# SBUF as one tensor, with ten 2 MB places for expert weights instead of eight

**Trace summary.** How to read it: one execution, slowest core, us unless ns; L and a number is a source line. 1 busy time by engine, 2 the same in 40 slices (tenths; PEclk the granted TensorE clock), 3 DMA queues, 4 the chain that set the end, 5 groups by cost and what they waited for, 6 DMA issues and landing times.

```text
span 1099.9 us, 13007 instructions
## 1 busy us (share of the span) xinstructions
PE 1034.3 (94%) x5035; PEld 430.3 (39%) x5035; DVE 314.9 (29%) x642; ACT 169.2 (15%) x377; POOL 52.6 (5%) x85
## 2 busy tenths in 40 slices
PE   6999888999999999999999999999898999999997
PEld 4686363434343434333333434333333333242432
DVE  1482552535313131312203131313131221213123
ACT  2246232111111111111010202020201102020100
POOL 5164100000000000000000000000000000000000
PEclk9999888999999999999999999999999999999999
DMA  9920657999999999999999999999999999999993
GB/s 344 286 115 17 239 221 306 381 427 428 427 428 428 428 426 429 428 429 429 429 428 429 428 428 428 426 429 428 428 428 428 429 428 429 428 429 427 426 427 139
DMA packets 33644, 421.10 MB, mean 383 GB/s; under 512 B 4962, under 2 KB 5330, under 8 KB 8894
## 3 DMA queue, kind: packets, MB, share of 16 engines
q1 hardware_dynamic: 32110, 417.69, 90.9%
q0 software_dynamic: 1264, 2.75, 0.8%
q10 hardware_dynamic: 240, 0.25, 0.1%
HBM read 419.41 MB, written 2.33 MB: 383 GB/s over the span
## 4 chain that ended last, share of the span: by engine, by line
PE 64%; DMA 31%; DVE 2%; ACT 1%; issue 1%; SPq 0%; DVEq 0%; ACTq 0%
PE ps L1647 25%; DMA ring<-in_w_gate_up_dram 25%; PE ps L1673 13%; DMA regX<-in_w_gate_up_dram 6%; PE ps L1550 5%; PE ps L1258 3%; PE ps L1235 3%; PE ps L1695 3%; PE ps L1436 2%; PE ps L1655 2%; PE ps L1261 2%; PE ps L1744 1%; PE ps L1557 1%; PE ps L1687 1%; PE ps L1337 0%
## 5 line engine op out<-in xcount | busy, mean ns | idle before, releaser
L1647 PE MATMUL ps<-ring,regA 128*64 128x512 f32 x1536 | 340.6, 594 | 26.7 <-DMA ring<-in_w_gate_up_dram 26.5
L1647 PEld LDWEIGHTS ps<-ring,regA 128*64 128x64 f32 x1536 | 107.9, 137 | 253.3 <-issue 199.5
L1673 PE MATMUL ps<-ring,regA 128*64 128x512 f32 x736 | 166.7, 602 | 2.9 <-issue 2.2
L1168 DVE TENSOR_SCALAR regA<-ps 128x512 f32<-128x512 f32 x32 | 22.1, 692 | 418.2 <-PE ps L1655 418.2
L702 ACT ACTIVATE regA<-regA 128x512 f32<-128x512 f32 x32 | 20.1, 630 | 658.7 <-DVE regA L1168 658.7
L1182 DVE COPY regA<-ps 64x512 f32<-64x512 f32 x60 | 41.3, 689 | 204.7 <-PE ps L1673 203.8
L1673 PEld LDWEIGHTS ps<-ring,regA 128*64 128x64 f32 x736 | 52.5, 138 | 103.8 <-issue 96.4
L1550 PE MATMUL ps<-regA 128*128 128x256 f32 (+1 forms) x256 | 66.2, 403 | 0.3 <-DVE regA L1054 0.3
L1647 PE MATMUL ps<-regX,regA 128*64 128x512 f32 x256 | 58.0, 595 | 4.8 <-DMA regX<-in_w_gate_up_dram 4.3
L1695 PE MATMUL ps<-regA 128*128 128x512 f32 x128 | 62.2, 607 | 0.0
L1647 PE MATMUL ps<-regA 128*64 128x512 f32 x256 | 57.6, 592 | 0.0
(11 more groups left out here) (300 smaller groups left out, 714.4 us busy)
## 6 DMA issues: line engine op xcount, KB each, us to landing
ring<-in_w_gate_up_dram SPq DMA_DIRECT2D x96, 2048.0 KB, 31.1
ring<-in_w_down_dram SPq DMA_DIRECT2D x48, 2048.0 KB, 35.5
regA<-in_w_gate_up_dram SPq DMA_DIRECT2D x16, 2048.0 KB, 30.4
regX<-in_w_gate_up_dram SPq DMA_DIRECT2D x16, 2048.0 KB, 31.0
regA<-in_w_down_dram SPq DMA_DIRECT2D x8, 2048.0 KB, 34.0
regX<-in_w_down_dram SPq DMA_DIRECT2D x7, 2048.0 KB, 35.7
regA<-in_w_in_dram SPq DMA_DIRECT2D x8, 896.0 KB, 12.0
ring<-in_w_out_dram SPq DMA_DIRECT2D x2, 1024.0 KB, 34.0
```

Source lines behind the costliest of these rows:

```text
L1168: dve.tensor_scalar(g_sb, gu[:, 0::2], LIMIT, None, ALU.min).then_inc(m_g, 1)
L1647: mm = pe.matmul(ps[64 * h:64 * h + 64, 1 + n, :], xT[:, kt, 64 * odd:64 * odd + 64], w[:, c:c + 512], start=(kt == 0), stop=False)
L1673: mm = pe.matmul(ps[64 * n:64 * n + 64, 0, :], actT[:, j, 64 * h:64 * h + 64], w[:, 1024 * j + 512 * n:1024 * j + 512 * n + 512], start=(h ...
```

**Timings so far.**

| What | Before |
|---|---|
| Time, median of three | 1103.49 us (1101.96 to 1104.14) |
| Profiled execution | 1101.82 us, of which the span is 1099.9 us |
| TensorE busy | 1034.3 us (94%) |
| VectorE busy | 314.9 us (29%) |
| ScalarE busy | 169.2 us (15%) |
| Moved by DMA | 421.10 MB, mean 383 GB/s |
| Chain that ended last | PE 64%, DMA 31% |

**Reference program.**

```python
def block(x, ...):
    h = rmsnorm(x, g_mix_norm)
    proj = einsum('bsd,de->bse', h, w_in)                 # w_in 1024 x 1792
    q, k, v, xr, yr = split(proj, ...)
    attn = window_attention(rope(norm(q)), rope(norm(k)), v, sinks)   # 8 heads of 64
    rnn = gelu(yr) * rglru(causal_conv(xr), h0)
    x = x + concat(rmsnorm(attn), rmsnorm(rnn)) @ w_out   # w_out 1024 x 1024
    return x + moe(rmsnorm(x), ...)

def expert_block(xb, e):                                  # 32 experts, top 4 of them for each row
    h = xb @ w_gate_up[e] + b_gate_up[e]                  # 1024 x 2048
    g, up = minimum(h[:, 0::2], 7), clip(h[:, 1::2], -7, 7)
    act = (up + 1) * (g * sigmoid(1.702 * g))
    return act @ w_down[e] + b_down[e]                    # 1024 x 1024, then times the gate
```

**Patch.** All of SBUF becomes one tensor: ten ring places of 2 MB, and behind them 12222 columns in which every other tile has an address (`beyond`), the experts' tiles over tiles of the early stages that are dead by then. `w_in` lies over places 6 to 9, and the tile `hT` reaches over the end of place 9. Places 6 and 7 are loaded when the input projection is done, 8 where 6 was loaded, and 9 at the end of the router's logits, where 7 was loaded one logit earlier. The loop of loads has turns of 60 pieces, five pairs. The constants come in five loads instead of two, the first expert biases and the tokens later, the down biases after the loop. Some expert tiles share memory: `act_sb` is `up_sb`, `actT` is `g_sb`, the sigmoid is written over `xg` or `xT`. The gates of the next pair are copied by two instructions instead of one.

```diff
-SLOTS = 8
+SLOTS = 10
+EARLY = 4
+ROUND = 5
...
-        ring = sb("ring", [P, 6, PIECE])
-        regA = sb("regA", [P, KT * D_IN + 5 * T + NC * (3 + NP_)])
...
+        EXTRA = 12222
+        mem = sb("mem", [P, SLOTS * PIECE + EXTRA])
+        slot = [mem[:, PIECE * s:PIECE * s + PIECE] for s in range(SLOTS)]
+        def beyond(n0, n):
+            return mem[:, SLOTS * PIECE + n0:SLOTS * PIECE + n0 + n]
...
+        w_in = mem[:, 6 * PIECE:6 * PIECE + KT * D_IN].rearrange("p (k n) -> p k n", k=KT)
+        hT_t = mem[:, SLOTS * PIECE - 2048:SLOTS * PIECE - 2048 + KT * T]
...
-            sp.dma_start(con[:, P:], a["const"][:, P:]).then_inc(s_con, 16)
+            for j in range(1, len(CONST_GROUPS)):
+                n0 = sum(GROUP_WIDTH[:j])
+                sp.dma_start(beyond(con_at[j], GROUP_WIDTH[j]), a["const"][:, n0:n0 + GROUP_WIDTH[j]]).then_inc(s_con, 16)
...
             sp.wait_ge(S["proj"], 14)
...
+            load_first(6)
+            load_first(7)
...
             sp.wait_ge(S["st_tr"], 3)
-            load_first(6)
+            load_first(8)
+            sp.wait_ge(s_kout, 16 * 7)
...
             sp.wait_ge(S["out_r"], 5)
             load_first(2)
-            sp.wait_ge(S["logit"], 2)
-            load_first(7)
-
-            with sp.Fori(0, E // 4 - 1) as u:
-                for n in range(4 * PIECES):
+            sp.wait_ge(S["logit"], NT)
+            load_first(9)
+
+            turn = ROUND * 2 * PIECES
+            with sp.Fori(0, 2) as u:
+                for n in range(turn):
                     x, j = divmod(SLOTS + n, PIECES)
-                    sp.wait_ge(m_used, u * (4 * PIECES) + (n + 1))
-                    load_piece(n % SLOTS, u * 4 + x, j)
+                    sp.wait_ge(m_used, u * turn + (n + 1))
+                    load_piece(n % SLOTS, u * (2 * ROUND) + x, j)
...
+            def put_gates(pair_cols):
+
+                dve.tensor_copy(xn_row[:, :, D + 1:WIDE], gate_cols[:, 0:2, pair_cols]).then_inc(m_oh, 1)
+                dve.tensor_copy(xnq[:, D // 4 + 1:D // 4 + 3], gate_cols[:, 2, pair_cols]).then_inc(m_oh, 1)
...
-            with pe.Fori(1, PAIRS // 2 - 1) as r:
-                pair(r * 2, r, 0, True)
-                pair(r * 2 + 1, r, 2, True)
+            for p in range(EARLY):
+                pair(p, 0, 2 * PIECES * p, True, first=(p == 0))
+            with pe.Fori(0, 2) as r:
+                for p in range(EARLY, EARLY + ROUND):
+                    pair(r * ROUND + p, r, 2 * PIECES * p, True)
```

More of the change, by code:

```diff
@@ L58 @@
 ADDS = 8
+EARLY = 4
+ROUND = 5
 PLACE = ((6, 7), (4, 5))
[L62 to L70, removed]
+CONST_GROUPS = [[("ident", 128)],
+                [("ind10", 50), ("rot", 128), ("cos", T), ("sin", T), ("mask", 256)],
+                [("diag", NS), ("mean", 1), ("valid", 1)],
+                [("selb", 2 * 64), ("slot", CAP), ("iota", E), ("tok", NT)],
+                [("tri", P), ("ones", P), ("same", P), ("trq", P)]]
+CONST_SIZES = [c for group in CONST_GROUPS for c in group]
+GROUP_WIDTH = [sum(w for _, w in group) for group in CONST_GROUPS]
 R_CONV, R_H0, R_CW, R_CB, R_BA, R_BX, R_LAM, R_GR, R_GA, N_VROWS = 0, 24, 32, 36, 37, 38, 39, 40, 41, 42
@@ L84, in sem @@
             return ctx.enter_context(nc.semaphore(name))
-        ring = sb("ring", [P, 6, PIECE])
-        regA = sb("regA", [P, KT * D_IN + 5 * T + NC * (3 + NP_)])
[L88 to L102, removed]
-        yg = xc
-        bd = sb("bd", [P, 2, NC, P])
-        vecg = sb("vecg", [P, NC * N_VROWS + 10])
+        EXTRA = 12222
+        mem = sb("mem", [P, SLOTS * PIECE + EXTRA])
@@ new lines, in hybrid_layer @@
+        ovi = sb("ovi", [1, 1 + N_OVER], I32)
+        slot = [mem[:, PIECE * s:PIECE * s + PIECE] for s in range(SLOTS)]
+        def beyond(n0, n):
+            return mem[:, SLOTS * PIECE + n0:SLOTS * PIECE + n0 + n]
+        small = beyond(64, 64)
+        smx = beyond(128, 64).rearrange("p (a b) -> p a b", a=4)
+        sink_p = beyond(202, 8)
+        sink_s = beyond(210, 1)[0:64, :]
+        gm = beyond(212, KT)
+        gateT = beyond(0, T)[0:E, :]
+        x_row = beyond(264, NT * D).rearrange("p (i n) -> p i n", i=NT)
@@ new lines, in hybrid_layer, with cc @@
+        xg = x_row[:, 2, :]
+        xq = beyond(3336, D // 4)
+        con_at = (3592, 9952, 192, 3720, 8416)
+        coff = {}
+        for at0, group in zip(con_at, CONST_GROUPS):
+            for name, width in group:
+                coff[name] = (at0, width)
+                at0 += width
+        def cc(name, p0=0, p1=P):
+            return beyond(*coff[name])[p0:p1, :]
+        ident = cc("ident")
+        w_in = mem[:, 6 * PIECE:6 * PIECE + KT * D_IN].rearrange("p (k n) -> p k n", k=KT)
@@ new lines, in hybrid_layer @@
+        hT_t = mem[:, SLOTS * PIECE - 2048:SLOTS * PIECE - 2048 + KT * T]
+        hT = hT_t.rearrange("p (k t) -> p k t", k=KT)
+        oT = hT_t[:, 1024:2080].rearrange("p (c t) -> p c t", c=NC)
+        yT = beyond(3948, NC * T).rearrange("p (c t) -> p c t", c=NC)
+        qk = beyond(5004, 5 * T).rearrange("p (c t) -> p c t", c=5)
+        xc = beyond(6324, NC * T).rearrange("p (c t) -> p c t", c=NC)
+        yg = xc
+        xe = beyond(7380, NC * (3 + NP_)).rearrange("p (c t) -> p c t", c=NC)
@@ L106, in hybrid_layer @@
+        bd = beyond(8928, 8 * P).rearrange("p (a c n) -> p a c n", a=2, c=NC)
+        kv_new = beyond(10916, 3 * P).rearrange("p (b n) -> p b n", b=3)
+        vT = beyond(11300, T)
+        wr = beyond(11564, KT * E).rearrange("p (k e) -> p k e", k=KT)
+        brt = beyond(11820, E)
+        qbd = beyond(11852, NS * 8).rearrange("p (b h) -> p b h", b=NS)
+        vecg = beyond(11948, NC * N_VROWS + 10)
         vec = vecg[:, 0:NC * N_VROWS].rearrange("p (c r) -> p c r", c=NC)
         vg = vecg[:, NC * N_VROWS:]
-        gm = sb("gm", [P, KT])
@@ L109, in hybrid_layer @@
[L109 to L117, removed]
-        ps = ctx.enter_context(nc.psum_tensor("ps", [P, 8, 512], F32))
-        def cc(name, p0=0, p1=P):
-            return con[p0:p1, COFF[name][0]:COFF[name][1]]
@@ L124, in hybrid_layer, with late @@
[L124 to L134, removed]
+        xs, ctmp, osum = (beyond(12126 + 32 * j, 32).rearrange("p (c b) -> p c b", c=NC) for j in range(3))
+        ps = ctx.enter_context(nc.psum_tensor("ps", [P, 8, 512], F32))
+        def late(n0, n):
+            return mem[:, 8 * PIECE + n0:8 * PIECE + n0 + n]
@@ L135, in hybrid_layer @@
+        rT, uT, hs = (late(NC * T * j, NC * T).rearrange("p (c t) -> p c t", c=NC) for j in range(3))
+        sq_rs = late(3 * NC * T, P)
+        tq = late(PIECE, NC * T).rearrange("p (c t) -> p c t", c=NC)
+        sq_r = tq
         tap = w_in[:, 7, 0:NP_]
-        tq = w_in[:, 4:8, NC * T:NC * T + T]
+        sq_f = late(PIECE, D // 2)
+        xqT = late(PIECE + 512, 2 * P).rearrange("p (h m) -> p h m", h=2)
         k_rows = vT[:, 0:2 * P].rearrange("p (n d) -> p n d", n=2)
-        sq_r = tq
@@ L139, in hybrid_layer @@
[L139 to L158, removed]
-        WIDE = D + 3
[L160 to L175, removed]
+        WIDE = D + 3
@@ new lines, in hybrid_layer @@
+        xn_row = beyond(3948, 2 * WIDE).rearrange("p (i n) -> p i n", i=2)
+        xnq = beyond(3948 + 2 * WIDE, D // 4 + 3)
+        idxg = beyond(6264, 3)
+        gft = beyond(6268, KT)
+        g_sb = beyond(6324, DG)
+        up_sb = beyond(6836, DG)
+        act_sb = up_sb
+        gated = beyond(7348, T)
+        place_cols = beyond(7612, NT * ITEMS).rearrange("p (i m) -> p i m", i=NT)
+        gate_cols = beyond(7756, NT * ITEMS).rearrange("p (i m) -> p i m", i=NT)
+        chosen = beyond(7612, 2 * NT * ITEMS)
@@ new lines, in hybrid_layer @@
+        xT_t = beyond(7900, KT * P)
+        xT = xT_t.rearrange("p (k t) -> p k t", k=KT)
+        bdf = beyond(8928, 8 * P)
+        oh = bdf[:, 0:384]
+        oht = bdf[:, 384:768]
+        rt = bdf[:, 768:1024]
+        bias_dn = bdf[0:E, :]
+        y_sb = [beyond(9952 + DG * j, DG) for j in range(2)]
+        b_gu_t = beyond(10976, DG)
+        b_gu = [[b_gu_t[64 * odd + 32 * n:64 * odd + 32 * n + 2, :] for n in range(2)] for odd in range(2)]
+        oneh = beyond(11564, NT * P).rearrange("p (i s) -> p i s", i=NT)
@@ L177, in hybrid_layer @@
+        tokens = beyond(11948, T)
+        sig_sb = [xg[:, 0:DG], xT_t[:, 0:DG]]
+        actT = g_sb.rearrange("p (j t) -> p j t", j=4)
+        actT_first = xg[:, DG:D].rearrange("p (j t) -> p j t", j=4)
         LAST_PAIR = [(odd, j) for odd in range(2) for j in range(GU)] + [(odd, GU + h) for odd in range(2) for h in range(2)]
[L179 to L183, removed]
@@ L185, in hybrid_layer @@
         w_out = [slot[3 - half].rearrange("p (c n) -> p c n", c=NC) for half in range(2)]
-        scr = ring[:, 4:6, :].rearrange("p s n -> p (s n)")
+        scr = mem[:, 4 * PIECE:6 * PIECE]
         diag_x = [scr[:, P * i:P * i + P] for i in range(NT)]
@@ L201, in hybrid_layer @@
         vc = scr[:, 7168:8192].rearrange("p (b n) -> p b n", b=NS)
```

(153 more changed lines are left out.)

**After the run.** The edit saved 0.91% of the run time.

The changed kernel took 1092.26 us (median of four runs, 1090.25 to 1093.04), the kernel before 1103.64 us beside it: a ratio of 0.9909, 95% interval 0.9889 to 0.9929 (the quotient of these two medians, 0.9897, lies inside it). The predicted time was 1093.9 us. The profiled execution took 1093.04 us, of which the span is 1091.2 us.

What follows compares the result with a forecast made beforehand. The prediction took the stream of expert weights to bound the kernel: two pieces landed earlier, 4.19 MB at 428 GB/s, take all 9.8 us off the end. It gave 1093.9 us, between 1090.5 and 1097.5.

Steps and rivals of the forecast that it cites:

- one step that wasn't needed: Before the experts: places 6 and 7 fill in the DMA gap at 95 us, place 9 in that at 160 us.
- The main cause: Expert weight stream: two more pieces land before the experts start, 4.19 MB at 428 GB/s, so it ends 9.8 us earlier.
- a lead of 9.8 us: Expert part: TensorE has 30.8 us of weight waits to lose and only 9.8 go, so the stream still fixes the end.
- some 150: Expert part: TensorE drains the lead first and meets the stream some 150 us later, then waits again.
- The strongest rival: Stated for a follow-up run: a deeper ring shrinks TensorE's waits after 490 us, 1092 to 1095 us; no chance given.
- a cost of some tenths: Split constants, second gate copy and shared tiles: engines with slack, or some tenths of a us before the experts.
- a longer early part: Early stages: shared tiles or new loads delay the first product; 12 us later gives 1105.7 us; slower kernel 0.04.

**Why the prediction was right, and one step that wasn't needed.**

**The main cause.** With two more places the stream of expert weights, which the DMA carries at 425 to 428 GB/s without a pause from 200 us to TensorE's last wait (418 between 760 and 800 us), is two pieces of 2 MB further along when it becomes the limit, and everything behind it ends earlier by the time of those two pieces. The forecast was 4.19 MB at 428 GB/s, 9.8 us. With eight of the ten places in use, and all else of the change kept but the length of the loop turns, the kernel took 1101.18 us against 1092.26 with ten: 8.9 us. In the profiles, the time from the experts' first product to TensorE's last wait for weights was 821.2 us before the change, 820.1 us with eight places in the new layout, 814.2 us with nine and 810.4 us with ten; the two places are worth 820.1 - 810.4 = 9.7 us. The bytes say the same: from the last pause of the DMA, which ends some 28 us after the first product, to that wait it moved 337.8 MB with eight places and 333.6 MB with ten, both at 426 GB/s.

**The stream sets the end, though TensorE is 94% busy.** The prediction took this from the waits: TensorE lost 30.8 us to weights, and a lead of 9.8 us could not use them up. That held. It still waited 19.6 us after the change. The first such wait came at 619 us instead of 483, so 136 us later, where the forecast had said some 150; and its last wait ended at 979.4 us instead of 987.9. After that wait 112 us of work follow in both kernels. The busy share alone would have said that there is little left for a load to gain.

The Trainium skill, in "DMA: Bandwidth & Descriptors", section "Where 436 GB/s comes from", gives 435.2 GB/s as the ceiling of the 16 ports into SBUF. The 425 to 428 GB/s of this kernel lie just below it. The same section says that for transfers between HBM and SBUF the HBM side binds, at about 358 GB/s; with one core running, the traces here show more.

**Not the depth.** The strongest rival was that a deeper ring evens out the stream while TensorE waits. A kernel with ten places that used only eight until piece 70, at 455 us and so ahead of TensorE's first wait at 481 us, and all ten from there on took 1101.45 us and kept 29.0 us of waits. From the first product to the last wait it took 820.0 us, as with eight places; since its loop turns are those of the change, they aren't the cause either. Depth that comes after the DMA is full brings nothing: a load is then issued earlier, and only stands in the queue longer (42 us to landing instead of 36).

**The step that wasn't needed.** The prediction let the pieces for places 6 and 7 land in the gap of the DMA at 95 us, and the one for place 9 in a second gap at 160 us, before the experts. That happened, but it was not what counted. With places 6 and 7 filled only after the router's logits the kernel took 1091.39 us, as fast as the change, and 810.6 us from first product to last wait. The DMA has some 8.5 us without work around the experts' first product, and it runs dry or nearly so once more between 192 and 198 us, when TensorE has given back the four places of the first gate-up matrix and is at its first down products. At that hole everything that may be issued has landed, in every one of these kernels, so the lead is the number of places, however early they were filled.

**The size.** The medians differ by 11.4 us, 1.6 more than forecast; the interval of the ratio, 0.9889 to 0.9929, holds everything from 7.8 to 12.3 us, and the ratio itself, 0.9909, makes 10.0 us. Of the medians' difference, some 2.6 us come with the rest of the change (1101.18 us with eight places against 1103.83 before, interval of the ratio 0.9966 to 0.9998, so 0.2 to 3.8 us), where the forecast had seen no gain, or a cost of some tenths; the profiles put 1.1 us of it among the experts. Which part brings it stays open, since no run took the layout and the small loads apart. The single profile showed 8.7 us, because in that execution the experts began 2.2 us late: TensorE's granted clock was 0.85 and 0.89 from 40 to 60 and 60 to 80 us, against 0.91 and 1.00 before. The kernel with places 6 and 7 filled late, whose instructions are the same up to there, was granted 0.91 and 1.00 and began at 166.9 us. So the delay is of the execution, not of the change.

**What did not come.** The forecast named a longer early part as the strongest way to a slower kernel, by tiles that now share memory or by loads in the way of small transfers. At the same granted clock the experts began at 166.4 to 167.6 us in the new layout and at 166.7 us before. Neither cost is to be seen.

**What to carry to other kernels.**

Where a stream of loads is the limit to the end, as here, more buffer brought the time of what it let land before the stream became the limit, once, and nothing for each turn of the ring: 9.7 us for 4 MB. Look for the last moment at which the queue runs dry because every place is full. The number of places at that moment is what counted here, and the order of the loads before it didn't. Read whether the stream is the limit from the waits that come last in the chain, not from the busiest engine.

**What the runs showed of the hardware.**

TensorE stood still once for 2.7 us in the middle of the experts, at 671.7 us, with no semaphore that the profile shows: this is where the first loop turn ends (nine pairs of some 56 us after the experts' first product at 168.9 us) and the engine jumps back. The table by stretch there, in the changed kernel:

```profile
671.00:674.00 3.00, 0.69 (x4) 0.00 (x0) 2.09 (x5) 0.00 (x0) 0.00 (x0) 1.00 0.98 410
674.00:677.00 3.00, 2.58 (x8) 0.83 (x10) 0.00 (x0) 0.00 (x0) 0.00 (x0) 0.72 1.03 437
677.00:680.00 3.00, 3.00 (x12) 0.96 (x10) 0.00 (x0) 0.00 (x0) 0.00 (x0) 0.71 1.01 421
680.00:683.00 3.00, 3.00 (x16) 1.03 (x14) 0.00 (x0) 0.00 (x0) 0.00 (x0) 1.00 1.00 426
```

After the idle time the granted clock was 0.72 and 0.71 for two of these stretches, so part of each at the lower level, 1.2 GHz, and then full again. The stop doesn't always cost clock: in the kernel that used eight places until 455 us it was 2.7 us as well, and the clock stayed at 1.00. The stop was 3.6 us with turns of four pairs (eight places) and 2.7 to 2.8 us with turns of five; with turns of three pairs (nine places) and of two (before) none is listed. It cost no time that shows: from the first product to the last wait the kernel with eight places took 820.1 us with it, the kernel before 821.2 without it.

The profile also shows what comes with the stop. The page lists a DMA queue for instructions (q8; packets, MB, share). In the changed kernel, between 671 and 674 us:

```profile
q8 instruction: 1, 0.02, 2.1%
```

This block of 16 KB starts between 671.5 and 671.7 us, as the stop begins, and takes 1.0 us. The other three kernels with turns of four or five pairs have a block within a us of the start of their stop too. From 390 to 990 us the changed kernel has 23 of them:

```profile
q8 instruction: 23, 0.38, 0.3%
```

The kernel before has none in that time, and the kernel with nine places none from 770 to 965 us, though its TensorE jumps back at 793 us. So a turn of three pairs was run a second time without a fetch, and turns of four and five were fetched anew. With a block every 26 us and a pair every 56, three pairs are by this estimate some 105 KB of instructions and four some 140. That the blocks are TensorE's is argued from this rhythm; the profile doesn't name their engine.

The Trainium skill, in "Runtime: NRT & Kernel Launch", section "Instruction fetch mechanics", says that a taken branch to a target outside the window of fetched instructions stops the engine until they are fetched. That the stop comes at the jump, only with the longer turns, and with a fetch, agrees. The section gives that window as two pages; the turn of three pairs, some 105 KB by the estimate and so over six blocks of 16 KB, was not fetched again, so here the window is larger.
